# Retention scores and values as three fp32r products of split operands, with half of the gate projection moved between them

**Profile.** How to read it: one execution, slowest core, us unless ns; L and a number is a source line. 1 busy time by engine, 2 the same in 40 slices (tenths; PEclk the granted TensorE clock), 3 DMA queues, 4 the chain that set the end, 5 groups by cost and what they waited for, 6 DMA issues and landing times.

```text
span 1995.7 us, 34686 instructions
## 1 busy us (share of the span) xinstructions
PE 1939.3 (97%) x13771; PEld 1644.4 (82%) x13771; DVE 1255.7 (63%) x2073; ACT 856.1 (43%) x1426; POOL 183.0 (9%) x188
## 2 busy tenths in 40 slices
PE   9999999999899999999999999999999999998997
PEld 8766999797569988787887878998888798677986
DVE  6666887576578865544545478444445844867667
ACT  5442665354336645232322325323222433854442
POOL 2022000002010001000000005000000430303000
PEclk9999999999999999999999999999999999999999
DMA  9589665465977656222222132332332363636662
GB/s 257 169 317 300 189 191 200 138 189 187 341 229 215 189 191 204 74 95 64 85 84 84 64 85 94 118 105 84 105 100 90 87 154 100 91 89 200 190 189 85
DMA packets 328078, 300.59 MB, mean 151 GB/s; under 512 B 35142, under 2 KB 248466, under 8 KB 327968
## 3 DMA queue, kind: packets, MB, share of 16 engines
q1 hardware_dynamic: 322960, 283.22, 46.9%
q0 software_dynamic: 5008, 15.82, 2.4%
HBM read 297.85 MB, written 1.15 MB: 150 GB/s over the span
## 4 chain that ended last, share of the span: by engine, by line
PE 84%; DVE 7%; DMA 3%; ACT 2%; issue 2%; POOL 1%; SPq 1%; DVEq 0%; POOLq 0%; ACTq 0%
PE ps L447 25%; PE ps L449 25%; PE ps L448 24%; DMA raw<-in_ada_w 2%; PE ps L2116 2%; PE ps L607 1%; DVE w_lo L429 1%; DMA nb<-in_nat_rpb 1%; DVE npr L2692 1%; PE ps L2097 1%; ACT xf L1811 1%; PE ps L2563 1%; PE ps L495 0%; SPq L2517 0%; PE ps L666 0%
## 5 line engine op out<-in xcount | busy, mean ns | idle before, releaser
L429 DVE TENSOR_TENSOR w_lo<-raw,w_hi 128x1024 fp32r<-128x1024 f32 x428 | 532.6, 1286 | 316.2 <-ACT w_hi L422 316.0
L422 ACT ACTIVATE w_hi<-raw 128x1024 fp32r<-128x1024 f32 x428 | 429.0, 1052 | 519.5 <-PE ps L447 438.6
L447 PE MATMUL ps<-zt_hi,w_hi 128*128 128x256 f32 x1216 | 337.7, 278 | 5.3 <-DVE zt_lo L1824 3.1
L449 PE MATMUL ps<-zt_hi,w_lo 128*128 128x256 f32 x1216 | 336.6, 277 | 0.0
L448 PE MATMUL ps<-zt_lo,w_hi 128*128 128x256 f32 x1216 | 336.6, 277 | 0.0
L447 PE MATMUL ps<-xt_hi,w_hi 128*128 128x256 f32 x864 | 240.0, 278 | 1.9 <-DVE w_lo L429 1.8
L449 PE MATMUL ps<-xt_hi,w_lo 128*128 128x256 f32 x864 | 239.5, 277 | 0.0
L448 PE MATMUL ps<-xt_lo,w_hi 128*128 128x256 f32 x864 | 239.5, 277 | 0.0
L447 PEld LDWEIGHTS ps<-zt_hi,w_hi 128*128 128x128 f32 x1216 | 228.8, 188 | 8.2 <-DVE zt_lo L1824 4.2
L448 PEld LDWEIGHTS ps<-zt_lo,w_hi 128*128 128x128 f32 x1216 | 228.3, 188 | 0.5
L449 PEld LDWEIGHTS ps<-zt_hi,w_lo 128*128 128x128 f32 x1216 | 228.4, 188 | 0.0
(11 more groups left out here) (392 smaller groups left out, 3285.7 us busy)
## 6 DMA issues: line engine op xcount, KB each, us to landing
raw<-in_mlp_w SPq DMA_DIRECT2D x128, 512.0 KB, 4.4
raw<-in_ada_w SPq DMA_DIRECT2D x96, 512.0 KB, 7.1
raw<-in_w_up SPq DMA_DIRECT2D x88, 512.0 KB, 5.0
raw<-in_w_in SPq DMA_DIRECT2D x56, 512.0 KB, 5.1
raw<-in_ret_w_in SPq DMA_DIRECT2D x48, 512.0 KB, 4.3
raw<-in_w_down SPq DMA_DIRECT2D x44, 512.0 KB, 4.2
raw<-in_nat_w_in SPq DMA_DIRECT2D x24, 512.0 KB, 5.1
raw<-in_w_out SPq DMA_DIRECT2D x16, 512.0 KB, 7.3
```

Of the source, the lines that this page charges most:

```text
L422: nc.scalar.activation(w_hi[:, t, w], raw[:, s, w], ACT.Copy).then_inc(on("w_hi"), act.gives("w_hi"))
L429: nc.vector.tensor_tensor(w_lo[:, t, w], raw[:, s, w], w_hi[:, t, w].bitcast(F32), ALU.subtract).then_inc(on("w_split"), dve.gives("w_split"))
L447: first = nc.tensor.matmul(out_ap, l_hi, r_hi, start=start, stop=False)
L449: return first, nc.tensor.matmul(out_ap, l_lo, r_hi, start=False, stop=stop)
```

**Timings so far.**

| | before |
|---|---|
| median of 3 runs | 1994.41 us (1991.74 to 1995.39) |
| profiled execution, its own time | 1997.46 us |
| span of its profile | 1995.7 us, mean granted clock 0.993 |
| TensorE matmul, weight load | busy 1939.3 us (97%), 1644.4 us (82%) |
| VectorE, ScalarE, GpSimd | busy 1255.7 us (63%), 856.1 us (43%), 183.0 us (9%) |
| DMA | 300.59 MB, 151 GB/s |

**Reference program.**

```python
scores = jnp.einsum('bhcd,bhsd->bhcs', qc, kc) * intra
out = (jnp.einsum('bhcs,bhse->bhce', scores, vc)
       + jnp.einsum('bhcd,bhde->bhce', qc * q_dec, state))
...
on = ((of - mu) * lax.rsqrt(var + LN_EPS)).astype(o.dtype)
return (on * jax.nn.silu(g)) @ w_o
```

**Modification.** Scores and values become three fp32r products each, of operands split into a rounded part and a rest. ScalarE rounds the turned q and k, v and the scores (`rqk`, `rv`, `rs_hi`); VectorE makes the rests (`rqk_lo`, `rv_lo`, `rs_lo`). The gate's first unit moves ahead of the values; as it writes banks 0 to 3, TensorE waits until VectorE has evicted all scores (`r_arg`). VectorE's order becomes: the split of that unit, four rests of v, three evictions of scores, three rests of scores. The normalized output goes to `ro`. The buffers of the rests share memory with `rg`, `rs`, `rt_hi` and `rt_lo`, and `rv` with `ro`.

```diff
 # TensorE
-            pe.eng.wait_ge(on("rqk"), pe.takes("rqk", 2))
+            pe.eng.wait_ge(on("rqk"), pe.takes("rqk", 4))
             for st in range(2):
                 for f in range(2):
-                    ins = T.matmul(ps[st][:, :], rqk[:, 1, f, st * P:(st + 1) * P], rqk[:, 0, f, :],
-                                   start=f == 0, stop=f == 1)
+                    k, q = (slice(None), 1, f, slice(st * P, (st + 1) * P)), (slice(None), 0, f, slice(None))
+                    ins = three(ps[st][:, :], rqk[k], rqk_lo[k], rqk[q], rqk_lo[q], f == 0, f == 1)[1]
                 ins.then_inc(on("rs_ps"), pe.gives("rs_ps"))
...
             ins.then_inc(on("rs_ps"), pe.gives("rs_ps"))
+            pe.eng.wait_ge(on("r_arg"), pe.takes("r_arg", 9))
+            rows_product(pe, [[ps[t][:, :]] for t in ALL], zt_hi, zt_lo, range(4), True, False, None)
             pe.eng.wait_ge(on("rv"), pe.takes("rv", 4))
-            pe.eng.wait_ge(on("rs"), pe.takes("rs", 2))
+            pe.eng.wait_ge(on("rqk"), pe.takes("rqk", 4))
...
+            pe.eng.wait_ge(on("rqk_c"), pe.takes("rqk_c", 8))
             for t in ALL:
                 if t == NT:
-                    pe.eng.wait_ge(on("rs"), pe.takes("rs"))
...
-                for n, (s_, v) in enumerate(keys):
-                    ins = T.matmul(ps[4 + t][:, :], s_, rv[:, v, :], start=n == 0, stop=n == len(keys) - 1)
+                    pe.eng.wait_ge(on("rqk_c"), pe.takes("rqk_c"))
+                for n, (m, q, v) in enumerate(keys_of(t)):
+                    T.matmul(ps[4 + t][:, :], rs_hi[:, m, q], rv[:, v, :], start=n == 0, stop=False)
+                    T.matmul(ps[4 + t][:, :], rs_hi[:, m, q], rv_lo[:, v, :], start=False, stop=False)
+            pe.eng.wait_ge(on("rs"), pe.takes("rs", 3))
+            for t in ALL:
+                keys = keys_of(t)
+                for n, (m, q, v) in enumerate(keys):
+                    ins = T.matmul(ps[4 + t][:, :], rs_lo[:, m, q], rv[:, v, :], start=False, stop=n == len(keys) - 1)
                 ins.then_inc(on("pv_ps"), pe.gives("pv_ps"))
-            rows_product(pe, [[ps[t][:, :]] for t in ALL], zt_hi, zt_lo, range(4), True, False, None)
 # ScalarE
+            for n in range(2):
+                act.eng.wait_ge(on("r_arg"), act.takes("r_arg", 2))
+                act_copy(rqk[:, n, :, SEQ:2 * SEQ], rqk_f[:, n, :, SEQ:2 * SEQ]).then_inc(
+                    on("rqk_c"), act.gives("rqk_c"))
             act.eng.wait_ge(on("proj_ps"), act.takes("proj_ps"))
             split_hi(act)
             for t in ALL:
                 act_copy(rv[:, t, :], ps[4 + t][:, :]).then_inc(on("rv"), act.gives("rv"))
+            for m in range(3):
+                act.eng.wait_ge(on("r_arg"), act.takes("r_arg"))
+                act_copy(rs_hi[:, m, :], rs[:, m, :]).then_inc(on("rqk_c"), act.gives("rqk_c"))
 # VectorE
                 for f in range(2):
-                    x, out_ = ps[2 * n + f], rqk[:, n, f, SEQ:2 * SEQ]
+                    ins = V.tensor_tensor(rqk_lo[:, n, f, 0:SEQ], ps[2 * n + f][:, 0:SEQ],
+                                          rqk[:, n, f, 0:SEQ].bitcast(F32), ALU.subtract)
+                ins.then_inc(on("rqk"), dve.gives("rqk"))
+                for f in range(2):
+                    x, out_ = ps[2 * n + f], rqk_f[:, n, f, SEQ:2 * SEQ]
...
+            for n in range(2):
+                dve.eng.wait_ge(on("rqk_c"), dve.takes("rqk_c"))
+                x = (slice(None), n, slice(None), slice(SEQ, 2 * SEQ))
+                V.tensor_tensor(rqk_lo[x], rqk_f[x], rqk[x].bitcast(F32), ALU.subtract).then_inc(
+                    on("rqk"), dve.gives("rqk"))
             split_lo(dve)
+            for t in ALL:
+                dve.eng.wait_ge(on("rv"), dve.takes("rv"))
+                V.tensor_tensor(rv_lo[:, t, :], ps[4 + t][:, :], rv[:, t, :].bitcast(F32), ALU.subtract).then_inc(
+                    on("rqk"), dve.gives("rqk"))
             for st in range(2):
                 dve.eng.wait_ge(on("rs_ps"), dve.takes("rs_ps"))
                 stt(rs[:, st, :], ps[st][:, :], RDK ** -0.5, wd[:, st, :], ALU.mult, ALU.mult).then_inc(
-                    on("rs"), dve.gives("rs"))
+                    on("r_arg"), dve.gives("r_arg"))
...
+            for m in range(3):
+                dve.eng.wait_ge(on("rqk_c"), dve.takes("rqk_c"))
+                V.tensor_tensor(rs_lo[:, m, :], rs[:, m, :], rs_hi[:, m, :].bitcast(F32), ALU.subtract).then_inc(
+                    on("rs"), dve.gives("rs"))
```

More of the change, by code:

```diff
@@ L133 @@
         "used conv_f": 4, "used gated": 4},
-    "scalar.ret": {"made w_hi": 16, "made a_step": 6, "made r_exp": 2, "made rqk_c": 4, "made rv": 4, "made rg": 4,
+    "scalar.ret": {"made w_hi": 16, "made a_step": 6, "made r_exp": 2, "made rqk_c": 9, "made rv": 4, "made rg": 4,
         "made rt_hi": 4, "used w_used": 8, "used raw_full0": 64, "used raw_full1": 64, "used raw_full2": 64,
-        "used raw_full3": 64, "used proj_ps": 3, "used rg_ps": 4, "used r_arg": 2, "used rt_ps": 4},
+        "used raw_full3": 64, "used proj_ps": 3, "used rg_ps": 4, "used r_arg": 9, "used rt_ps": 4},
     "scalar.mlp4": {"made w_hi": 16, "made relu": 8, "made hh_hi": 8, "used w_used": 8, "used raw_full0": 64,
@@ L144 @@
         "used w_hi": 8, "used tap_f": 8, "used silu_f": 4, "used h_hi": 4},
-    "vector.ret": {"made w_split": 16, "made v_step": 43, "made pow_in": 1, "made y_add": 8, "made r_arg": 2,
-        "made rqk": 2, "made rs": 3, "made ro": 4, "made rt": 4, "used w_hi": 16, "used pow_out": 1,
-        "used r_exp": 2, "used rqk_c": 4, "used rs_ps": 3, "used pv_ps": 4, "used rg": 4, "used rt_hi": 4,
+    "vector.ret": {"made w_split": 16, "made v_step": 41, "made pow_in": 1, "made y_add": 8, "made r_arg": 9,
+        "made rqk": 8, "used rv": 4, "made rs": 3, "made ro": 4, "made rt": 4, "used w_hi": 16, "used pow_out": 1,
+        "used r_exp": 2, "used rqk_c": 9, "used rs_ps": 3, "used pv_ps": 4, "used rg": 4, "used rt_hi": 4,
         "used dn_ps": 8},
@@ L154 @@
     "tensor.ret": {"made w_used": 8, "made proj_ps": 3, "made rg_ps": 4, "made rs_ps": 3, "made pv_ps": 4, "made rt_ps": 4,
-        "made dn_ps": 8, "used w_split": 16, "used rqk": 2, "used rv": 4, "used rs": 3, "used ro": 4, "used rg": 4,
+        "made dn_ps": 8, "used w_split": 16, "used rqk": 8, "used r_arg": 9, "used rqk_c": 9, "used rv": 4, "used rs": 3, "used ro": 4, "used rg": 4,
         "used rt": 4, "used y_add": 8},
@@ L313, in build @@
         sr = tensors(pr)
-        rqk = sr("rqk", [2, 2, 2 * SEQ])
-        rv = sr("rv", [2 * NT, RDV])
+        rqk = sr("rqk", [2, 2, 2 * SEQ], F32R)
+        p1 = ExitStack()
+        rv = tensors(p1)("rv", [2 * NT, RDV], F32R)
+        p1.close()
+        ro = sr("ro", [2 * NT, RDV])
+        p2 = ExitStack()
+        rv_lo = tensors(p2)("rv_lo", [2 * NT, RDV], F32R)
+        p2.close()
         rg = sr("rg", [2 * NT, RDV])
+        p3 = ExitStack()
+        rs_lo = tensors(p3)("rs_lo", [3, 2 * SEQ], F32R)
+        p3.close()
         rs = sr("rs", [3, 2 * SEQ])
+        p4 = ExitStack()
+        rqk_lo = tensors(p4)("rqk_lo", [2, 2, 2 * SEQ], F32R)
+        p4.close()
+        p5 = ExitStack()
+        rqk_f = tensors(p5)("rqk_f", [2, 2, 2 * SEQ])
+        p5.close()
         rt_hi = sr("rt_hi", [4, 2 * SEQ], F32R)
@@ L321, in build @@
         pq.close()
+        p6 = ExitStack()
+        rs_hi = tensors(p6)("rs_hi", [3, 2 * SEQ], F32R)
+        p6.close()
         rt_lo = sr("rt_lo", [4, 2 * SEQ], F32R)
@@ L2102, in pe_head @@
                     c = SEQ + st * P
-                    ins = T.matmul(ps[2][:, st * SEQ:(st + 1) * SEQ], rqk[:, 1, f, c:c + P],
-                                   rqk[:, 0, f, SEQ:2 * SEQ], start=f == 0, stop=f == 1)
+                    k, q = (slice(None), 1, f, slice(c, c + P)), (slice(None), 0, f, slice(SEQ, 2 * SEQ))
+                    ins = three(ps[2][:, st * SEQ:(st + 1) * SEQ], rqk[k], rqk_lo[k], rqk[q], rqk_lo[q], f == 0,
+                                f == 1)[1]
             ins.then_inc(on("rs_ps"), pe.gives("rs_ps"))
+            pe.eng.wait_ge(on("r_arg"), pe.takes("r_arg", 9))
@@ L2106, in pe_head, with keys_of @@
+            rows_product(pe, [[ps[t][:, :]] for t in ALL], zt_hi, zt_lo, range(4), True, False, None)
             pe.eng.wait_ge(on("rv"), pe.takes("rv", 4))
-            pe.eng.wait_ge(on("rs"), pe.takes("rs", 2))
+            pe.eng.wait_ge(on("rqk"), pe.takes("rqk", 4))
+            def keys_of(t):
+                keys = [(st, slice(t * P, (t + 1) * P), st) for st in range(2)]
+                if t >= NT:
+                    keys += [(2, slice(st * SEQ + (t - NT) * P, st * SEQ + (t - NT + 1) * P), NT + st)
+                             for st in range(2)]
+                return keys
@@ L2133, in pe_head @@
                 for f in range(4):
-                    ins = T.transpose(ps[4 + t][:, hs(f)], rv[:, t, hs(f)], ident)
+                    ins = T.transpose(ps[4 + t][:, hs(f)], ro[:, t, hs(f)], ident)
```

(23 more changed lines are left out.)

**Estimate beforehand.** TensorE was taken to bound the retention heads. A 4.1 us wait against 3.1 us saved lost 1.0 us a head, 4 us in all, or 1998.4 us; 1.6 us for the clock gave 2000 us, between 1993 and 2007.

**Effect.** Change in run time: +0.50%.

| | before | after |
|---|---|---|
| median of 9 runs each | 1994.41 us (1986.55 to 2002.97) | 2003.82 us (1998.5 to 2011.35) |
| ratio, 95% interval | | 1.0050 (1.0031 to 1.0068) |
| profiled execution, its own time | 1997.46 us | 2011.35 us |
| span of its profile | 1995.7 us | 2009.4 us |
| mean granted clock in the profile | 0.993 | 0.990 |

The kernel became slower by 9.4 us, half a per cent. TensorE's matmuls are busy for as long as before, although the fp32r products cost less. Where the saving went, and the 9.4 us with it, the rows show: TensorE stood, and then worked at a lower clock. The profiled execution of the changed kernel was the slowest of its nine.

What follows compares the result with a forecast made beforehand.

Steps and rivals of the forecast that it cites:

- TensorE's own saving: Scores and values in retention heads: TensorE's work falls from about 15.5 to 12.4 us, 3.1 us less in each of four.
- The stand: Behind each retention head's scores TensorE waits about 4.1 us for VectorE's evictions, leaving a loss of 1.0 us a head.
- The clock: Behind the wait in some heads, granted clock at 0.50 costs one to two microseconds more each; 1.6 us in total.
- The rest of the change: Rounding, rests of the scores and later normalization lie under the moved unit and the second gate unit, adding no time.
- The other side, 1990 us: VectorE's rests of v cost less or overlap; wait about 2 us, each head gains 1 us: about 1990 us; faster 0.15.

**Why the prediction was right.**

The forecast was slower, 2000 us between 1993 and 2007; measured were 2003.82 us against 1994.41. The mechanism was the forecast one, a stand of TensorE and a low clock behind it. That the median fell inside the range owes something to luck: with the loss of the profiled heads (3.55 us each, below) the time would be 1994.4 + 14.2 = 2008.6 us, and the changed kernel, run again beside the kernel before at 1997.71 us, took 2010.94 us, both above the range.

**The main cause.** In each of the four retention heads TensorE stands for 3.6 to 3.7 us behind the scores, because VectorE makes the four rests of v before it evicts the scores; and behind the stand TensorE's granted clock is 0.50, the 1.2 GHz level. With these two in, a head takes 109.28 us instead of 105.73. Of the 3.55 us, 0.88 is the stand less what the cheaper products save, and 2.67 the clock. With the evictions put ahead of the rests, and nothing else changed, the stand is 1.24 us, the clock doesn't fall, a head takes 104.22 us and the kernel 1989.57 us, faster than before the change (ratio 0.9963).

**TensorE's own saving.** Forecast: scores 4.1 us and values 8.3 us, 3.1 us less a head than in plain fp32. In the trace, scores from 826.44 to about 830.6 and values from 848.25 to 856.46, so 4.2 and 8.2 us. Right.

**The stand.** Forecast: the gate's unit can begin 8.2 us after the scores, TensorE stands for 4.1 us, and a head loses 1.0 us. Measured: it begins 7.97 us after them, the stand is 3.64 us, and with the stand filled by throwaway products, so that only the clock differs, a head loses 0.88 us. Right.

**The clock.** This is the term that was mis-sized. Forecast were one to two microseconds in some heads, 1.6 us in total. It fell in all four heads in both profiles of the changed kernel. In the first it costs 109.28 - 106.61 = 2.67 us a head, 10.7 us in all, against the kernel with the stand filled by throwaway products; the products behind the stand start 0.43 us apart instead of 0.23 for about 6 us. The Trainium skill, "TensorE: Matmul & The Clock Gate", section "HAM oscillation — how this bites in real kernels", says that a wait between groups of matmuls (there a wait for a DMA) can let the gate throttle, so that the next group starts cold; the trace agrees, with 0.50 behind each stand. In the second profile one of the four falls was over sooner, and its head took 108.28 us, so about 1.7 for the clock. The forecast price of one fall was thus right for a short fall and too low for the others; what it had wrong was above all in how many heads the fall comes.

In the profiled executions the four heads lose 4 x 3.55 = 14.2 us and the spans differ by 13.7 us; the medians differ by 9.4 us. That other executions had fewer or shorter falls would explain this. Their mean granted clock points that way: the four of the nine with 0.992 or 0.993 took 1998.50 to 2002.06 us, the five with 0.987 to 0.990 took 2003.82 to 2011.35. But that mean covers the whole kernel, in the later runs of the changed kernel it doesn't go with the time (2015.10 and 2016.61 us at 0.991, 2010.51 at 0.987), and only one of the nine has a trace, so it stays open.

**The rest of the change.** Forecast: the added rounding, the rests of the scores and the later normalization lie under the moved unit and the second gate unit and cost nothing. Right: the kernel with the evictions first has all the added rounding and rests and gains 1.51 us a head, where its cheaper products and its shorter stand were reckoned at 1.55.

**The other side, 1990 us.** It was to come about if the evictions were as early as before; a wait of about 2 us was to be left, and each head to gain 1 us. With the evictions put ahead of the rests the first one starts 3.65 us after the scores (3.64 before the change), the wait is 1.24 us, a head gains 1.51, and the kernel took 1989.57 us.

**The move.** With the gate's first unit back behind the values the kernel took 2010.39 us (ratio 1.0068) and TensorE stood for 3.79 us, now for the rounded scores. A head took 109.23 us without the move and 109.28 with it, so in this order of VectorE's work the move gains nothing. Whether it does with the evictions first was not run.

**What to carry to other kernels.**

When products get cheaper on the engine that bounds, look at what evicts them: the wait behind the last product is set by the order of work on the evicting engine, and work that nobody needs yet (here the rests of v, needed only behind a gate unit of 11 us) belongs behind the evictions that another unit waits for. Price a stand of a busy TensorE as the stand plus what the clock takes behind it; here the second was three times the net loss from the first (2.67 against 0.88 us a head), where the clock stayed low longest. Products whose result nobody reads can tell the two apart in a trace.

**What had not been expected of the hardware.**

Stands of nearly the same length did and did not bring the half clock. In the changed kernel, with 8 throwaway products put into each stand, 1.7 to 1.9 us were left, and the half clock came in two of four heads of one execution (1.79 and 1.86 us, but not 1.87 and 1.72); with the evictions first, stands of 1.2 to 1.3 us brought it in none of four; stands of 3.6 to 3.8 us (the change itself in two executions, and the change without its move) brought it in all twelve heads traced. The clock didn't always fall during the stand: in the two heads with 8 throwaway products it fell 1.1 to 1.4 us after TensorE had resumed. Two of the executions traced (the second of the change, and that with 8 throwaway products) also show about 1.2 us more in the projections between the first and the second head, where TensorE waited for nothing; what it was isn't known.
